# Second block's projections in three passes, with values and memory queries computed beside q and k

### What is the reference?

```python
h = rms_norm(x, g_mix)
sb_q, sb_k, sb_v, d_q, d_k, d_v, m_q = jnp.split(h @ w_in, IN_SPLITS, axis=-1)   # 3*512, 3*768, 512
# stick-breaking attention, 8 heads of 64
z = q @ k * dh ** -0.5
log_keep = jnp.where(past, jax.nn.log_sigmoid(-z), 0.0)
between = lax.cumsum(log_keep, axis=3, reverse=True) - log_keep
a = jnp.where(past, jnp.exp(jax.nn.log_sigmoid(z) + between), 0.0)
o_sb = a @ v
# dilated mixture, 3 groups of 4 heads of 64, dilations 1, 4, 16
q, k = rms_norm(d_q, g_q), rms_norm(d_k, g_k)
s = q @ k * dh ** -0.5 - slopes * (gap * dilation)       # lse and softmax, then mixed over the groups by lse
# memory attention, 4 heads of 128 over 256 memory rows
kv = rms_norm(mem, g_mem) @ w_kv
q, k = rms_norm(m_q, g_q), rms_norm(kv[:, :, 0], g_k)     # softmax(q @ k * 128 ** -0.5) @ v
gates = sigmoid(h @ w_gate + b_gate)
merged = gates[0] * (o_sb @ w_o_sb) + gates[1] * (o_dil @ w_o_dil) + gates[2] * (o_mem @ w_o_mem)
x = x + merged @ w_out
```

### What does the change do?

The norm writes its high and low parts (HTh in X's place, HTl) and keeps no whole HT. Eight product units follow the eight of q and k, for the stick values and the memory queries, in the same three passes. X is spilled to DRAM (xs) and read again in the gates; the memory queries are spilled to DRAM (mqs) and read in the next stage. The stick stage has 28 jobs instead of 32, all in three passes of fp32r over weights that ScalarE (high) and VectorE (low) split in halves while the stage runs, in two buffers of 24,576 bytes. The transposes of the stick units alternate between two banks, the squares of the head norms move from VectorE to ScalarE, and root, norm and turn come one step further apart; gains are folded into copies. In the next stage the memory branch has 4 projection jobs instead of 8 and its sums, turns and norms lie on other steps; the bias table is loaded first, in two halves. The gates no longer split HT. The diff, cut to its core:

```diff
-    tiles.append(kxn(w[:, 3840:4352]))
+    mem_q = kxn(w[:, 3840:4352])
...
-                                if u == 0 and not self.split:
-                                    e.wait_ge(*self.h_lo(k + 1))
...
-                            e.activation(r(self.HTh[:, k, :]), HT[:, k, :], ACT.Copy).then_inc(*self.h_hi.up(1))
...
-                            e.tensor_tensor(r(HTl[:, k, :]), HT[:, k, :], self.HTh[:, k, :], ALU.subtract).then_inc(*self.h_lo.up(1))
...
+            WM, WMr = (nc.alloc_sbuf_tensor_at(n, [128, 4096], F32, offset=second_at)[:, :] for n in ("WM", "WMr"))
+            WVH = nc.alloc_sbuf_tensor_at("WVH", [128, 4096], F32, offset=out_at + 24576)[:, :]
+            SECOND = [(W2[0][0], UP[1][1], W2[0][1]), (W2[1][0], UP[0][1], W2[1][1]), (W2[2][0], WVH, W2[2][1]), (WM, UP[1][1], WMr)]
+            stage = DN[0][0].rearrange("p (b n) -> p b n", b=4)
+            FREE[21], FREE[22], FREE[23] = q_mm(4), q_mm(8), q_mm(12)
...
+            JW = [[nc.alloc_sbuf_tensor_at(f"J{n}{s}", [128, 3072], F32, offset=w_at + 24576 * s + 12288 * (n == "h"))[:, :] for n in ("w", "h", "l")] for s in range(2)]
+            jw_hi, jw_lo, j_mm = sem("jw_hi", True), sem("jw_lo", True), sem("j_mm", True)
+
+            def load_job(e, t):
+
+                if t >= 26:
+                    e.wait_ge(*j_mm(4 * (t - 26) + 4))
+                e.dma_start(JW[t % 2][0][:, 0:sizes[t]], w_src(t)).then_inc(*w_in[t % NS].up(16))
+
+            def act_job(e, t, part):
+                if part == 0:
+                    wait_weight(e, t)
+                    if t >= 26:
+                        e.wait_ge(*j_mm(4 * (t - 26) + 4))
+                c = span(part, sizes[t] // 2)
+                e.activation(r(JW[t % 2][1][:, c]), JW[t % 2][0][:, c], ACT.Copy).then_inc(*jw_hi.up(1))
+
+            def dve_job(e, t, part):
+                c = span(part, sizes[t] // 2)
+                e.wait_ge(*jw_hi(2 * (t - 24) + part + 1))
+                e.tensor_tensor(r(JW[t % 2][2][:, c]), JW[t % 2][0][:, c], JW[t % 2][1][:, c], ALU.subtract).then_inc(*jw_lo.up(1))
...
+            def act_second(e, g):
+                raw, hi, lo = SECOND[g]
+                if g < 3:
+                    wait_weight(e, 21 + g)
+                else:
+                    e.wait_ge(*m_in(16))
+                    e.wait_ge(*q_mm(4))
                 for n in range(2):
-                    e.activation(r(second_hi[t][:, span(n, 2048)]), weight(t)[:, span(n, 2048)], ACT.Copy).then_inc(*qw_hi.up(1))
-
-            def dve_second(e, t):
+                    e.activation(r(hi[:, span(n, 2048)]), raw[:, span(n, 2048)], ACT.Copy).then_inc(*qw_hi.up(1))
...
-                    e.activation(r(h2h[:, k, :]), bank[k], ACT.Copy, scale=norm2.gain[:, k:k + 1]).then_inc(*h2_hi.up(1))
-                    if k % 2:
-                        e.wait_ge(*h2_lo(k))
-                        e.activation(HT[:, k - 1, :], bank[k - 1], ACT.Copy, scale=norm2.gain[:, k - 1:k]).then_inc(*n_keptA.up(1))
-                act_second(e, 22)
+                    e.activation(r(HTh[:, k, :]), bank[k], ACT.Copy, scale=norm2.gain[:, k:k + 1]).then_inc(*h2_hi.up(1))
+                act_second(e, 1)
+                e.wait_ge(*n_rows(12))
                 for tb in range(4):
-                    e.activation(X[:, tb, :], XN[:, tb, 0:1024], ACT.Copy, scale=RT[:, tb:tb + 1]).then_inc(*f_fin.up(1))
+                    e.activation(XN[:, tb, 0:1024], XN[:, tb, 0:1024], ACT.Copy, scale=RT[:, tb:tb + 1]).then_inc(*f_fin.up(1))
+                act_second(e, 2)
...
-                    e.scalar_tensor_tensor(r(h2l(k)), bank[k], norm2.gain[:, k:k + 1], h2h[:, k, :], ALU.mult, ALU.subtract).then_inc(*h2_lo.up(1))
-                    if k % 2:
-                        e.tensor_scalar(HT[:, k, :], bank[k], norm2.gain[:, k:k + 1], None, ALU.mult).then_inc(*n_keptV.up(1))
-                dve_second(e, 22)
+                    e.scalar_tensor_tensor(r(HTl[:, k, :]), bank[k], norm2.gain[:, k:k + 1], HTh[:, k, :], ALU.mult, ALU.subtract).then_inc(*h2_lo.up(1))
+                dve_second(e, 1)
+                dve_second(e, 2)
...
-                norm2.wait(e)
...
+                for u in range(8, 16):
+                    g, tb = divmod(u, 4)
+                    e.wait_ge(*qw_lo(2 * g + 2))
+                    e.wait_ge(*(q_keptV if u % 2 else q_keptA)((u - 8) // 2 + 1))
+                    hi, lo = SECOND[g][1:]
+                    for k in range(8):
+                        c = span(k, 512)
+                        e.matmul(bank[u - 8], r(HTl[:, k, span(tb)]), r(hi[:, c]), start=k == 0, stop=False)
+                        e.matmul(bank[u - 8], r(HTh[:, k, span(tb)]), r(lo[:, c]), start=False, stop=False)
+                        i = e.matmul(bank[u - 8], r(HTh[:, k, span(tb)]), r(hi[:, c]), start=False, stop=k == 7)
+                    i.then_inc(*q_mm.up(1))
...
+                    load_weights(e, 24)
+                    e.wait_ge(*f_fin(4))
+                    e.dma_start(d["xs"].rearrange("(b p) n -> p b n", p=128), XN[:, :, 0:1024]).then_inc(*xs_done.up(16))
+                    e.wait_ge(*xs_done(16))
+                    e.dma_start(WM, w_src(MQ)).then_inc(*m_in.up(16))
+                    e.wait_ge(*q_mm(8))
+                    load_job(e, 24)
+                    e.wait_ge(*q_mm(12))
+                    load_job(e, 25)
+                    loaded[0] = 31
+                    for tb in range(4):
+                        e.wait_ge(*(q_keptV if tb % 2 else q_keptA)(7 + tb // 2))
+                        e.dma_start(d["mqs"][span(tb), :], stage[:, tb, :]).then_inc(*mq_done.up(16))
+                    e.wait_ge(*mq_done(64))
...
+                    for u in range(0, 16, 2):
+                        if u == 4:
+                            act_second(e, 3)
+                        if u == 14:
+                            for part in range(2):
+                                act_job(e, 24, part)
                         e.wait_ge(*q_mm(u + 1))
-                        e.activation((qT, kT)[u // 4][:, u % 4, :], bank[u], ACT.Copy, scale=(0.125, 1.0)[u // 4]).then_inc(*q_keptA.up(1))
...
+                TB = (bank[1], bank[7])
...
-                            f = e.transpose(bank[1][:, span(j)], Z[n % 6][:, span(j)], ident)
+                            f = e.transpose(TB[n % 2][:, span(j)], Z[n % 6][:, span(j)], ident)
...
+                        hi, lo = JW[t % 2][1:]
                         if u >= 2:
                             e.wait_ge(*j_out(u - 1))
-                        if u >= 28:
-                            e.wait_ge(*j_cols(u - 27))
+                        if u >= 24:
+                            e.wait_ge(*j_cols(u - 23))
+                        xh, xl = (HPh, HPl) if u >= 24 else (HTh, HTl)
+                        bk = bank[4 + u % 2][:, 0:w]
                         for k in range(8):
-                            i = e.matmul(bank[4 + u % 2][:, 0:w], lhs(k), weight(t)[:, span(k, w)], start=k == 0, stop=k == 7)
+                            if u % 4 == 0 and k % 4 == 0:
+                                e.wait_ge(*jw_lo(2 * (t - 24) + k // 4 + 1))
+                            c = span(k, w)
+                            e.matmul(bk, r(lhs(xl, k)), r(hi[:, c]), start=k == 0, stop=False)
+                            e.matmul(bk, r(lhs(xh, k)), r(lo[:, c]), start=False, stop=False)
+                            i = e.matmul(bk, r(lhs(xh, k)), r(hi[:, c]), start=False, stop=k == 7)
                         i.then_inc(*j_mm.up(1))
...
+                    n = step - 5
+                    if 0 <= n < 16:
                         e.wait_ge(*j_norm(n + 1))
+                        if n:
+                            e.wait_ge(*j_keep(n))
+                        for j in range(3):
+                            i = e.transpose(bank[6][:, span(j)], SV[n % 5][:, span(j)], ident)
+                        i.then_inc(*j_turn.up(1))
...
+                    n = step - 3
+                    if 0 <= n < 16:
+                        e.wait_ge(*j_var(n + 1))
                         if n >= 2:
-                            e.wait_ge(*j_keepA(n - 1))
-                        for j in range(3):
-                            i = e.transpose(bank[6 + n % 2][:, span(j)], SV[n % 4][:, span(j)], ident)
-                        i.then_inc(*j_turn.up(1))
-
-                def act_jobs(e, step):
-                    u = step - 4
-                    if 4 <= u < 20:
-                        n = u - 4
+                            e.wait_ge(*j_norm(n - 1))
+                        act_inverse_root(e, rt[n % 2], va_[n % 2]).then_inc(*j_root.up(1))
...
+                            e.activation(sq[u % 2], bank[4 + u % 2][:, 0:w], ACT.Square).then_inc(*j_sq.up(1))
...
+                    if step < 24 and step % 4 in (1, 2):
+                        act_job(e, 25 + step // 4, step % 4 - 1)
...
+                    if step < 24 and step % 4 in (2, 3):
+                        dve_job(e, 25 + step // 4, step % 4 - 2)
```

(126 more changed lines are left out.)

230 lines of the change are left out of this document (93 added, 137 removed).

### Where does the old version spend its time?

The page is one execution under the profiler, slowest core; times in us unless marked ns, Lnnn a source line. Parts: engine busy times, 40 slices in busy tenths (PEclk is TensorE's granted clock), DMA queues, the critical chain, the costliest instruction groups (busy, mean ns, idle before and its releaser), DMA issues. The chain is left out here.

```text
span 3073.7 us, 36029 instructions
## 1 busy us (share of the span) xinstructions
PE 2922.2 (95%) x13679; PEld 2348.8 (76%) x13679; DVE 2016.0 (66%) x3259; ACT 1316.5 (43%) x2119; POOL 412.3 (13%) x293
## 2 busy tenths in 40 slices
PE   7999999799997898989899999999999989999999
PEld 5756787688885655746566678999999988888887
DVE  4584433588887246524522268889898868888887
ACT  4344522477776223424312143346667643333322
POOL 0000000010011000000000000021111324555442
PEclk9999999799998998989799999999999999999999
DMA  4120072467776110210022132477777989999997
GB/s 163 46 66 18 24 182 102 188 264 284 294 267 239 69 55 28 83 57 22 0 88 87 64 141 106 137 248 248 259 286 285 351 319 334 391 393 391 392 389 264
DMA packets 159468, 585.94 MB, mean 191 GB/s; under 512 B 15169, under 2 KB 86465, under 8 KB 131009
## 3 DMA queue, kind: packets, MB, share of 16 engines
q1 hardware_dynamic: 100544, 421.59, 37.5%
q0 software_dynamic: 41472, 138.45, 12.2%
q10 hardware_dynamic: 17280, 23.60, 2.1%
HBM read 556.81 MB, written 64.52 MB: 202 GB/s over the span
## 5 line engine op out<-in xcount | busy, mean ns | idle before, releaser
L2185 POOL DMA_INDIRECT RG<-in_un,EI x128 | 182.0, 1422 | 1420.5 <-DVE EI L2437 1014.9
L2185 POOL DMA_INDIRECT RG<-in_vn,EI x128 | 185.2, 1447 | 258.0 <-DVE X L2199 228.7
L2556 PE MATMUL bank<-VH,GL 128*128 128x512 f32 x768 | 208.5, 393 | 0.4 <-DVE GL L2251 0.4
L2552 PE MATMUL bank<-VH,GH 128*128 128x512 f32 x768 | 208.0, 392 | 0.0
L2199 DVE SCALAR_TENSOR_TENSOR X<-RG,DG,X 128x1024 f32<-128x1024 f32 x128 | 164.1, 1282 | 49.9 <-DMA RG<-in_vn,EI 44.0
L2196 DVE CUSTOM_DVE_ANT_0 RG<-RG,HR 128x1024 f32<-128x1024 f32 x128 | 156.5, 1222 | 35.8 <-DMA RG<-in_un,EI 35.1
L2166 PE MATMUL bank<-HTl,UH1r 128*128 128x384 f32 x512 | 177.1, 346 | 0.0
L2166 PE MATMUL bank<-HTl,UH0r 128*128 128x384 f32 x512 | 175.8, 343 | 1.0 <-ACT UH0r L2151 1.0
L2167 PE MATMUL bank<-HTh,UH1r 128*128 128x384 f32 x512 | 172.8, 338 | 0.0
L2167 PE MATMUL bank<-HTh,UH0r 128*128 128x384 f32 x512 | 171.4, 335 | 0.0
L2556 PEld LDWEIGHTS bank<-VH,GL 128*128 128x128 f32 x768 | 144.1, 188 | 33.3 <-DVE GL L2251 0.9
(11 more groups left out here) (618 smaller groups left out, 7409.9 us busy)
## 6 DMA issues: line engine op xcount, KB each, us to landing
UR<-in_u SPq DMA_DIRECT2D x64, 1024.0 KB
VR<-in_vn SPq DMA_DIRECT2D x32, 2048.0 KB, 9.8
UP<-in_wup SPq DMA_DIRECT2D x22, 2048.0 KB, 7.7
DN<-in_wdn SPq DMA_DIRECT2D x32, 1024.0 KB, 7.3
W<-in_weights SPq DMA_DIRECT2D x20, 1536.0 KB, 7.1
W<-in_weights SPq DMA_DIRECT2D x14, 2048.0 KB, 8.4
wspill<-VR SPq DMA_DIRECT2D x12, 2048.0 KB, 9.1
aspill<-GA ACTq DMA_DIRECT2D x120, 192.0 KB
```

The costliest lines, as they stand in the source:

```text
L2185: e.indirect_dma_start(RG[q % RR], None, d["un" if what == "u" else "vn"][:, :], off).then_inc(*row_in[q % RR].up(16))
L2552: e.matmul(bk, r(gh[:, a, t]), r(vh[:, a, :]), start=g == 0 and a == 0, stop=False)
L2556: e.matmul(bk, r(gl[:, a, t]), r(vh[:, a, :]), start=False, stop=False)
```

### What were the times without the change?

| what | us |
|---|---|
| median of 3 runs | 3076.75 |
| lowest, highest | 3073.93, 3079.72 |
| the profiled execution's own time | 3075.49 |
| span of the profiled execution | 3073.7 |
| PE busy | 2922.2 (95%) |
| DVE busy | 2016.0 (66%) |
| ACT busy | 1316.5 (43%) |

### Faster or slower?

The edit saved 1.6% of the run time.

| what | us |
|---|---|
| median before, same chip | 3075.34 (4 runs, 3073.30 to 3079.72) |
| median after | 3028.41 (4 runs, 3025.42 to 3033.95) |
| ratio | 0.9844, 95% interval 0.9829 to 0.9859 |
| the profiled execution's own time, its span | 3025.42, 3023.3 |

What follows compares the result with a forecast made beforehand. TensorE was taken to set the pace where the change acts. First stretch +43, stick stage -50, memory and dilated stage -28, gates -6 summed to -41, so 3036 us, range 3012 to 3060.

Steps and rivals of the forecast that it cites:

- The stick stage: Stick-breaking stage, 250.5 us with TensorE busy 230.4: cheaper products shorten it to some 200 us, -50.
- 68 us of TensorE work: Stick stage: three passes make 104 us of products in place of 172, so TensorE loses 68 us, not all expected as gain.
- keeping TensorE 80% busy: Stick stage: with about 162 us of TensorE work left, separate transpose bank and later hand-overs hold it about 80% busy.
- The way to the other side: Stick stage not shorter, its 41 steps bound by in-order ScalarE-VectorE waits; about 3086 us; chance of slower 0.07.
- The size of the work: Stick-stage products: 0.18 us a pass for 384 columns, 0.12 for 256; three passes make 69 + 35 = 104 us.
- The first stretch: Query and key products: eight more units +45.6 us, memory-query store about +4, no interleaved HT about -7; sum +43.
- the 7 that were forecast: First stretch: the high part goes straight to TensorE without HT interleaved, about 7 us back.
- The dilated and memory stage: Stage shorter by 28 us: memory-query products and most of the start go, but the dilated chain needs some time itself.
- 28.5 us of memory-query products: Memory and dilated stage: these products go, 28.5 us, all while TensorE is full.
- The start: Memory and dilated stage: most of its 13 us start goes, the bias table VectorE awaits 12.8 us now sent first, halved.
- The gates: First 17 us run at clock 0.58 behind the split of HT, now already done: -6 us, less a little for reloading X.

### Why was the prediction right, and which of its steps were not?

The forecast was 3036 us, 41 us less, with a range of 3012 to 3060; measured were 3028.4 us, 46.9 less. The direction and the size were right. The main cause was given too small a place, and the size came out partly by luck, because misses in two steps offset each other.

**The main cause.** The hand-overs of the stick stage are the points at which one engine's list waits for another's: the root, norm and turn of the head norms now one step later and the copy of the turned result two, two transpose banks for the stick units, the mask first on VectorE. Together they are worth 47 us in the changed kernel, the whole size of the gain: with them put back alone the kernel took 3075.5 us, as slow as before the change (ratio 1.0012, interval 0.9994 to 1.0031). The three passes in place of plain products are worth 24 us (3052.0 us with plain products), and with both put back it took 3103.5 us. So the ledger is: hand-overs and passes together -75 us, all the rest of the change +29 us (3103.5 against 3074.4), in sum -46 beside the measured -46.9. Two limits belong to these prices. The 47 us hold in the changed kernel, whose ScalarE also has the squares and the weight splits in its list; what the new hand-overs would give the kernel before, no run shows. And the kernel with plain products still split its weights, so the 24 us are not net of the splitting; of them 11.1 lie in the stick stage, while the next stage, with the same code, was 14.6 us longer in that run's profile (191.7 against 177.1) at a granted clock of 0.73 against 0.80.

**The stick stage: predicted 50 us shorter, measured 61.5 (253.4 to 191.9 us).** I put the saving down to 68 us of TensorE work and gave the hand-overs the part of keeping TensorE 80% busy. The failed step is that attribution, and both of its terms were off. TensorE's busy time in the stage fell by 45.8 us (232.7 to 186.9) and not by 68, and 28.5 of that were the four value jobs that only moved. Its idle time fell from 20.7 to 5.1 us, so it is 97% busy and not 80%. At 80% busy the 187 us of work would have taken 234 us (an estimate from these two figures): the sum came near only because both terms missed, in opposite directions. With the old hand-overs the three passes leave the stage at 238.2 us. The way to the other side that I named, a stage bound by in-order waits between ScalarE and VectorE with a time near 3086 us, is close to what that run shows at 3075.5 us, with TensorE in the chain of waits as well; in the changed kernel the new hand-overs keep it away.

**What the loop was.** The turn is TensorE's transposes of the normalized queries or keys. ScalarE's list held the copy of the turned queries at the same step as the turn, which TensorE does after that step's product. ScalarE waited for it (4.5 us in one step before), gave late the inverse root of the next norm and the copy that frees the product's bank, and TensorE waited in turn; a step took 8.1 us, and 6.9 us with three passes in the same loop. With the copy a step after the turn it takes 5.65 us. With the norms' steps put back alone the kernel took 3063.2 us, with the single transpose bank and the mask last alone 3038.5 us. In the stage itself these two cost 20.8 and 3.1 us, and all hand-overs put back together 46.3 us, more than the sum. The kernel with all of them back also had its norms' turns in two banks again, so part of that excess may be its own.

**The size of the work: predicted 104 us for the products, 0.18 us at 384 columns and 0.12 at 256.** The timeline has 0.175 us at 384, 0.120 at 256 where the input columns lie side by side, and 0.236 where they are read four apart, in four of the twelve value jobs. That makes 384 x 0.175 + 192 x 0.120 + 96 x 0.236 = 113 us, 9 more than predicted. These 9 us are part of the 22 us that TensorE's busy time fell short of the forecast 68; no run separated the rest. The Trainium skill ("FP8 and Floating Point Precision", TensorE Precision Notes) gives true FP32 as four passes through the array; here a plain 384-column product took about 0.64 us and three fp32r passes 0.525, a ratio of 1.22 where passes of equal length would give 1.33, so the trace agrees in direction and roughly in size.

**The first stretch: predicted +43, measured +45.7 and -6.0, that is +39.7 us.** The eight units more cost what the eight had cost, 0.23 us a pass; dropping the whole copy of the input took away a wait of TensorE for it, 6.13 us before the first product in the kernel before, about the 7 that were forecast (in the profiles of the kernels with the changed code the first product starts between 1004.2 and 1010.9 us, so the 6.0 between two profiles alone would not show it); between the last product and the stick stage TensorE waits 3.2 us.

**The dilated and memory stage: predicted -28, measured -27.8.** The total is right in the profiles compared and its parts are not. The total is partly luck too: in the profiles of three kernels whose code for this stage is that of the changed kernel it was 14.6 to 17.4 us longer, at a lower granted clock (0.71 to 0.73 against 0.80), and in two others 1.4 and 6.5 us longer. I had counted the 28.5 us of memory-query products in full. In the kernel before, leaving out seven eighths of them (24 us of TensorE) saved only 16 us, 19 in the stage, which fits a dilated chain that needs part of that time itself. The start gave less than I had hoped too, because VectorE still waits 9.2 us for the first half of the bias table; what made up for it, the warming products that are gone or the memory steps that lie later, no run separated. As the same queries cost 96 x 0.23 = 22 us in their new place, the move by itself brings about nothing, by this estimate.

**The gates: predicted -6, measured -0.7 us.** The step that failed was to read the low clock and the split of HT in that stretch as the bound. Both kernels start the gates with 2.8 us of ScalarE and 3.4 us of VectorE on the first weight tile, and their first product follows that (6.9 and 6.2 us after the start); the split of HT ran beside it. The slow TensorE ahead of it was the tail of the mixture, unchanged. Reading X again costs nothing: from the gates' first product to the end both kernels take the same within 0.1 us.

### What carries over to other kernels?

When several engines run parallel lists step by step, ask of each wait not only whether the data is ready on average, but where the producer's instruction stands in its own list: a consumer placed at the same step as a producer that stands behind the long product holds up everything behind it in its list. Here the hand-overs together gave 47 us, at the price of one more buffer and a transpose bank taken from the norms, and 35 of them hung on the steps of the head norms. Three fp32r passes in place of a plain product gave 24 us, their splitting not counted, and work moved to an earlier stage gave about nothing where it had stood partly in the shadow of a chain. A busy share of 86% (204.8 of 238.2 us with the old hand-overs) still hid 46 us: TensorE's idle time there was 33.4 us, and its granted clock 0.87 against 0.93 in the changed kernel.

### What did the runs show of the hardware?

**Reading the stationary operand four columns apart doubled a pass.** Contiguous and strided input in the changed kernel's timeline, both 256 columns, PEld being the weight load:

```profile
1189.96 0.19 PEld L1829 LDWEIGHTS bank<-Jl,Xr 128*128 128x128 f32 x1
1190.07 0.28 PE L1829 MATMUL bank<-Jl,Xr 128*128 128x256 f32 x1
1190.07 0.19 PEld L1830 LDWEIGHTS bank<-Jh,Xr 128*128 128x128 f32 x1
1190.19 0.28 PE L1830 MATMUL bank<-Jh,Xr 128*128 128x256 f32 x1
...
1209.66 0.33 PEld L1829 LDWEIGHTS bank<-Jl,Xr 128*128 128x128 f32 x1
1209.80 0.40 PE L1829 MATMUL bank<-Jl,Xr 128*128 128x256 f32 x1
1209.89 0.33 PEld L1830 LDWEIGHTS bank<-Jh,Xr 128*128 128x128 f32 x1
1210.03 0.40 PE L1830 MATMUL bank<-Jh,Xr 128*128 128x256 f32 x1
```

The load record goes from 0.19 to 0.33 us and the distance of two passes from 0.12 to 0.236 us, 96 times: some 11 us, at a granted clock of 1.00 in both places. The Trainium skill ("TensorE: Matmul & The Clock Gate", LDWEIGHTS) gives a load's time by the number of its columns; both have 128 here, so the measurement differs from it for a strided fp32r operand. That packing these columns would give the 11 us back was not tried.

**The same stage ran at two lengths, by the clock.** The dilated and memory stage has the same code after the change and in the run with one transpose bank, yet it took 177.1 us in one profile and 194.4 in the other (table load to the gates' table load). The windows of 40 us that begin 60 us after its start, the changed kernel and then the one-bank run:

```profile
1350.70:1390.70 40.00, 37.38 (x222) 29.73 (x221) 22.36 (x88) 24.57 (x89) 0.00 (x0) 1.00 0.11 41
```

```profile
1352.60:1392.60 40.00, 37.79 (x129) 26.69 (x129) 12.64 (x47) 15.39 (x52) 0.00 (x0) 0.58 0.11 40
```

At a granted clock of 0.58, near the level of 1.2 GHz, TensorE got through 129 records where it got through 222 at 1.00, with no more idle time. In the kernel with the norms' steps back the stage took 194.5 us as well, with plain products 191.7, with plain products and old hand-overs 183.6, with all hand-overs back 178.5. The four runs of the one-bank kernel took 3032.9, 3033.3, 3043.6 and 3043.8 us, and the profile is of the third. So the excess of a single experiment over 3028.4 us can hold up to 17 us that stem from the clock of the next stage and not from the edit's own stage, which is why the lengths of the stick stage are given beside the times; what set the clock there stays open.
